# Decoder step: sample keys turned in place, GpSimd's gathers and pair sums put in another order

## The chip, the cores and the metric

One core of one Trainium2 chip runs the whole program. The metric is device microseconds of one execution; lower is better. The kernel before took 1275.4 us (median of 3 runs, 1269.09 to 1276.86).

## The reference, cut to what matters

One inference step of a one-layer decoder runs over a prompt (512 tokens) and over 8 sample sequences of 4 tokens each. All arithmetic here is float32. The change touches only the attention of the samples, which for one sequence ("batch" b in the kernel) is:

```
# cmp_past, slc_past: 4096 cached tokens each, (2, 2 heads, 64) per token, through a page table
kc, vc = compress_blocks(cat(cmp_past, kv_c))      # two-layer MLP over overlapping blocks of 32
p_c = masked_softmax(q . kc);   o_c = p_c . vc
imp = p_c.sum(heads) @ overlap_matrix              # 65 blocks of 64 tokens
idx = top_k(imp + 1e4 * forced, 16)                # blocks that the second branch may see
p_s = masked_softmax(q . slc_keys[idx]);  o_s = p_s . slc_values[idx]
p_w = masked_softmax(q . win_keys);       o_w = p_w . win_values
o = g0 * o_c + g1 * o_s + g2 * o_w
```

The kernel does not gather the chosen blocks: it scores all 4096 cached keys and adds a large negative number where a block was not chosen.

## The kernel before, in words

The program has five hand-written instruction streams (TensorE, VectorE, ScalarE, GpSimd, SyncE) that wait for each other by semaphores; nothing reorders them. The sample attention is the loop over 8 batches between 398 and 738 us of the span.

**Three big buffers** of 4 MB (`bufs`: creg, ringreg, sreg) go round. Batch b has its compression rows in `cmp_buf(b)` = bufs[2b % 3] and its selection rows (keys and values) in `slc_rows(b)` = bufs[(2b+1) % 3]. So `cmp_buf(b+1)` is the buffer of `slc_rows(b-1)`, and `slc_rows(b+1)` is that of `cmp_buf(b)`.

**GpSimd** fills them: `cmp_load(b)` (L647) issues 8 indirect gathers of 512 KB, `slc_load(b)` (L654) one of 4 MB, all on one software queue. For each batch it also adds 8 pairs of turned rows (`pair_sums_of`, L676, one for each quarter k of the MLP's first layer) and multiplies twice in the GELU of the values (L687 and L690, for batch b-1). Two sums of the MLP's weights (L674) are made once, ahead of batch 0. In the loop of batch b, after the 8 pair sums, it waits for `pv_done` (the last product with the values of b-1), issues the 8 gathers of b+1, waits for `sc_s` (the scores of batch b) and issues the selection gather of b+1.

**VectorE** turns 32x32 blocks: `turn_in(b, k)` (L2167) the compression rows, 8 for each batch, the first of which waits for all 8 gathers; the fifth waits until TensorE has used the first (a ring of four). `keys_in(b, a)` (L2182) turns the keys of the selection rows, 4 pieces, and of the window, a fifth, into `key_tiles(b)`, which lies in the used-up `cmp_buf(b)`. Between these stand, for b-1: `chosen` (top 16), `masked`, `maxima` (ends at L2254), and the closing rows.

**TensorE** in batch b: `outer` and `inner` (two products for each quarter k; `inner` needs the pair sum of k), then `cmp_values(b-1)`, then `outer`(4), `tail_turned(b-1)` (transposes at L1152, after ScalarE's exponentials at L1604), `outer`(5), `inner`(4), `inner`(5), `tail_values(b-1)` (sets `pv_done`), `cmp_keys`, `outer`(6), `inner`(6), `cmp_scores`, `block_scores(b)`, `outer`(7), `inner`(7), `importance(b)`. All go through the helper at L367.

`block_scores(b)` computes 64 products of 32x32 weights with 288 columns (256 of the selection keys and 32 of the window keys), 16 tiles of the array side by side. The trace shows two instructions for each float32 product, so 128.

**SyncE** loads the window rows of b (512 KB, and two pieces of 2 KB) when `pv_done` has reached b, the same point at which GpSimd may gather for b+1.

Of the kernel before, what the change touches and what calls it, by code (L numbers as in the profile page):

```python
# [21 lines left out]
LP = 512  # L22
# [62 lines left out]
def build(nc, a, out):  # L85
# [4 lines left out]
    with ExitStack() as ctx:  # L90
# [163 lines left out]
        def cmp_buf(b):  # L254
            return bufs[2 * b % 3]
# [6 lines left out]

        def key_tiles(b):
            return cmp_buf(b)[:, 0:4 * QG * KW].rearrange("p (k a n) -> p k a n", k=4, a=QG)
        WBF = RS[:, SPAN * KVW:SPAN * KVW + 4 * KVW]
# [235 lines left out]
        def _(pool):  # L501
# [63 lines left out]

            nc.gpsimd.memset(rmask, 1.0).then_inc(sem("rmask"), 1)
            pool.wait_ge(sem("rmask"), 1)
            nc.gpsimd.memset(rmask[:, 0:LP].rearrange("p (c i) -> p c i", i=CH)[:, :, 0:1], 0.0).then_inc(sem("rmask"), 1)
            pool.wait_ge(sem("rmask"), 2)
            nc.gpsimd.memset(rmask[:, LP:NT].rearrange("p (c i) -> p c i", i=DS)[:, :, 0:1], 0.0).then_inc(sem("rmask"), 1)  # L570

# [74 lines left out]

            def cmp_load(b):  # L647

                for n in range(8):
                    nc.gpsimd.indirect_dma_start(out=cmp_buf(b)[:, n * XB:(n + 1) * XB], out_offset=None, in_=cmp_table,  # L650
                                                 in_offset=bass.IndirectOffsetOnAxis(ap=idxc[:, n // 4, n % 4, b:b + 1], axis=0)
                                                 ).then_inc(sem(f"cmp_in{b % 2}"), 16)

            def slc_load(b):  # L654

                nc.gpsimd.indirect_dma_start(out=bufs[(2 * b + 1) % 3], out_offset=None, in_=a["slc"],
                                             in_offset=bass.IndirectOffsetOnAxis(ap=idx[:, b:b + 1], axis=0)
                                             ).then_inc(sem("slc_in"), 16)

# [10 lines left out]
            pool.wait_ge(sem("zs"), 8)  # L670
            slc_load(0)
            pool.wait_ge(sem("s0_in"), 16 * 33)
            for c in range(2):
                nc.gpsimd.tensor_tensor(WS[:, c, :, :], W1[:, c, 0, :, :], W1[:, c, 1, :, :], ALU.add).then_inc(sem("w1_sum"), 1)  # L674

# [5 lines left out]

            for b in range(DB + 1):
                for k in range(NX if b < DB else 0):
                    pair_sums_of(NX * b + k)
                    if b and k == 4:
                        pool.wait_ge(sem("cmp_sq"), 2 * b)
                        nc.gpsimd.tensor_tensor(hgx, hgx, HXS[:, :, :], ALU.mult).then_inc(sem("cmp_poly"), 1)  # L687
                    if b and k == 5:
                        pool.wait_ge(sem("cmp_tanh"), 2 * b)
                        nc.gpsimd.tensor_tensor(hgx, hgx, HXS[:, :, :], ALU.mult).then_inc(sem("cmp_g"), 1)  # L690
                if b + 1 < DB:
                    if b:
                        pool.wait_ge(sem("pv_done"), b)
                    cmp_load(b + 1)
                    pool.wait_ge(sem("sc_s"), b + 1)
                    slc_load(b + 1)
# [18 lines left out]
        def _(pe):  # L715
# [427 lines left out]
            def group(a_):  # L1143

                return slice(a_ * ROWS, (a_ + 1) * ROWS)
# [63 lines left out]
            def block_scores(b):  # L1209

                kt = key_tiles(b)
                if b:
                    pe.wait_ge(sem("pt_ev"), b * 3)
                    pe.wait_ge(sem("o_ev"), b * 2)
                pe.wait_ge(sem("kt_t"), b * 5 + 5)
                for k in range(4):
                    for i in range(4):
                        for a_ in range(QG):
                            matmul(PS[group(a_), sc_banks[i], 0:KW], qb[group(i), k, :], kt[group(i), k, a_, :], k == 0, k == 3)
                matmul(PS[:, 7, KW:KW + 2 * DS], q4, knew[:, :, :].rearrange("p a q -> p (a q)"), True, True).then_inc(sem("sc_s"), 1)  # L1220
# [565 lines left out]
        def _(dve):  # L1786
# [192 lines left out]
            link(nc.vector.tensor_tensor(LA[:, :, :], LA[:, :, :], DM[:, :, :], ALU.subtract))  # L1979
            dve.wait_ge(sem("rmask"), 3)  # L1980
            for h in range(2):
# [188 lines left out]
            def keys_in(b, a_):  # L2170

                kt = key_tiles(b)
                if a_ < QG:
                    if a_ == 0:
                        dve.wait_ge(sem("slc_in"), 16 * b + 16)
                    out = kt[:, :, a_, 0:8 * 32].rearrange("p k (t n) -> p t k n", t=8)
                    src = slc_rows(b)[:, 8 * a_:8 * a_ + 8, 0, :].rearrange("p t (k d) -> p t k d", k=4)
                else:
                    dve.wait_ge(sem("win_in"), 48 * b + 48)
                    out = kt[:, :, :, 8 * 32:KW].rearrange("p k a n -> p a k n")  # L2180
                    src = WBV[:, :, 0, :].rearrange("p t (k d) -> p t k d", k=4)
                nc.vector.transpose(out, src).then_inc(sem("kt_t"), 1)  # L2182

# [392 lines left out]
```

## Time and profile before

| | |
|---|---|
| median of 3 runs | 1275.4 us (1269.09 to 1276.86) |
| the profiled execution | 1275.87 us, its span 1274.1 us |
| TensorE matmul busy | 1142.2 us (90%), 7702 instructions |
| VectorE busy | 705.5 us (55%) |
| GpSimd busy | 287.5 us (23%) |
| ScalarE busy | 286.3 us (22%) |
| software DMA queue (all gathers) | 69.38 MB, 14.1% of 16 engines' span |
| chain that ended last | PE 70%, DVE 11%, POOL 6%, DMA 6%, issue 3%, ACT 3% |
| granted TensorE clock, mean | 0.937 |

The span leaves out 1.8 us of the execution's own time. A busy TensorE is not TensorE at its peak. The chain is the work that ended last, followed backward; of the sample loop it says who released whom. Idle time of an engine that does not bound costs nothing.

### The profile page before, as it was taken

Reading aid. Unit: us, or ns where it says so; the run is one execution under the profiler, and the core shown is the slowest. Engines: PE = TensorE matmul, PEld = TensorE weight load, DVE = VectorE, ACT = ScalarE, POOL = GpSimd, SP = SyncE. Lnnn points to the kernel's source line nnn. Section 1 sums busy time; section 2 is a strip of 40 time slices with the busy share of each in tenths; the row PEclk is TensorE's granted clock in tenths of the full one; section 3 lists DMA queues with packets and bytes.
Section 4 is the critical chain, followed back from the end, with each engine's and each line's share of the span. In section 5 each row is a group of like instructions: output and inputs, shape, how many; then the busy total and the mean of one; then the engine's idle time right before and its main releaser. Section 6 shows DMA issues by size and latency. Waiting matters only on the chain.

```text
span 1274.1 us, 19365 instructions
## 1 busy us (share of the span) xinstructions
PE 1142.2 (90%) x7702; PEld 895.0 (70%) x7702; DVE 705.5 (55%) x1544; ACT 286.3 (22%) x727; POOL 287.5 (23%) x333
## 2 busy tenths in 40 slices
PE   6899999786998779779777999899999999999996
PEld 3577776654766567557655778678887888888884
DVE  3753431896785658556745844654546454472345
ACT  2111110633662122222212221322111111100004
POOL 7200000245345544554454400200002000000000
PEclk8799999877999898889889899999999999999998
DMA  7634332237003643663475321512222121212201
GB/s 277 262 142 172 150 133 71 87 140 203 2 2 149 265 180 125 258 274 109 180 280 197 122 113 46 220 66 72 94 69 96 66 99 56 98 62 91 92 1 70
DMA packets 36840, 165.30 MB, mean 130 GB/s; under 512 B 4969, under 2 KB 15817, under 8 KB 27609
## 3 DMA queue, kind: packets, MB, share of 16 engines
q1 hardware_dynamic: 25304, 94.78, 20.4%
q0 software_dynamic: 11312, 69.38, 14.1%
q8 instruction: 55, 0.90, 0.3%
q14 instruction: 25, 0.20, 0.1%
q10 hardware_dynamic: 144, 0.04, 0.0%
HBM read 158.84 MB, written 9.24 MB: 132 GB/s over the span
## 4 chain that ended last, share of the span: by engine, by line
PE 70%; DVE 11%; POOL 6%; DMA 6%; issue 3%; ACT 3%; SPq 0%; ACTq 0%; DVEq 0%; POOLq 0%
PE PS L367 69%; DVE zreg L2167 2%; DMA sreg<-in_cmp_dram,idxc 2%; POOL creg L650 2%; POOL sreg L650 2%; DMA ringreg<-in_cmp_dram,idxc 1%; DMA creg<-in_cmp_dram,idxc 1%; POOL ringreg L650 1%; DVE pmx L2251 1%; ACT zreg L1604 1%; PE PS L1152 1%; DVE zreg L2241 1%; DVE smx L2249 1%; DMA ptc<-in_ptab_dram 1%; POOL ptc L519 1%
## 5 line engine op out<-in xcount | busy, mean ns | idle before, releaser
L367 PE MATMUL PS<-zreg,w 128*128 128x256 f32 (+1 forms) x544 | 148.7, 434 | 51.0 <-DVE zreg L2167 50.6
L367 PEld LDWEIGHTS PS<-zreg,w 128*128 128x128 f32 (+1 forms) x544 | 111.2, 216 | 76.2 <-issue 57.8
L367 PE MATMUL PS<-creg,ringreg 128*128 128x272 f32 (+1 forms) x564 | 146.3, 404 | 4.2 <-ACT creg L1476 3.5
L367 PE MATMUL PS<-mixreg,w 128*128 128x272 f32 (+1 forms) x596 | 139.5, 386 | 9.9 <-DVE mixreg L2032 4.2
L367 PEld LDWEIGHTS PS<-mixreg,w 128*128 128x128 f32 x596 | 110.3, 195 | 32.0 <-issue 8.3
L367 PE MATMUL PS<-mixreg,ringreg 128*128 128x272 f32 (+1 forms) x532 | 131.0, 399 | 1.1 <-DVE sreg L2399 1.0
L367 PEld LDWEIGHTS PS<-creg,ringreg 128*128 128x128 f32 (+1 forms) x564 | 105.5, 189 | 34.7 <-issue 10.7
L367 PEld LDWEIGHTS PS<-mixreg,ringreg 128*128 128x128 f32 (+1 forms) x532 | 98.9, 189 | 23.6 <-issue 1.5
L680 POOL TENSOR_TENSOR zreg<-zreg 128x512 f32<-128x512 f32 x64 | 83.2, 1319 | 107.0 <-DVE zreg L2167 107.0
L367 PE MATMUL PS<-zreg 128*128 128x256 f32 (+4 forms) x320 | 91.2, 408 | 4.5 <-DVE ringreg L2109 2.8
L367 PE MATMUL PS<-mixreg,sreg 128*128 128x272 f32 x352 | 87.8, 397 | 0.0
L367 PEld LDWEIGHTS PS<-mixreg,sreg 128*128 128x128 f32 x352 | 66.7, 192 | 13.3
L367 PEld LDWEIGHTS PS<-zreg 128*128 128x128 f32 (+1 forms) x320 | 58.9, 193 | 15.8 <-issue 3.7
L367 PE MATMUL PS<-sreg,ringreg 128*128 128x128 f32 (+2 forms) x488 | 55.2, 309 | 7.6 <-POOL sreg L668 6.4
L367 PEld LDWEIGHTS PS<-sreg,ringreg 128*128 128x128 f32 (+2 forms) x488 | 46.9, 189 | 17.9 <-POOL sreg L668 9.1
L668 POOL TENSOR_SCALAR sreg<-ident,ringreg 128x128 f32<-128x128 f32 x64 | 37.8, 602 | 52.5 <-DVE ringreg L2130 49.8
L2167 DVE STREAM_TRANSPOSE zreg<-sreg 128x1024 f32<-128x1024 f32 x24 | 28.7, 1225 | 33.3 <-DMA sreg<-in_cmp_dram,idxc 31.1
L367 PE MATMUL PS<-zreg,sreg 128*128 128x272 f32 (+1 forms) x192 | 44.0, 446 | 1.2 <-ACT zreg L1569 1.2
L2167 DVE STREAM_TRANSPOSE zreg<-creg 128x1024 f32<-128x1024 f32 x24 | 28.7, 1226 | 28.6 <-DMA creg<-in_cmp_dram,idxc 22.4
L367 PE MATMUL PS<-creg,w 128*128 128x272 f32 x176 | 43.9, 392 | 0.0
L367 PEld LDWEIGHTS PS<-zreg,sreg 128*128 128x128 f32 (+1 forms) x192 | 33.9, 188 | 9.1 <-ACT zreg L1569 1.4
L2468 DVE TENSOR_TENSOR creg<-creg,PS 128x272 f32<-128x272 f32 x17 | 7.4, 436 | 57.6 <-PE PS L367 57.5
(403 smaller groups left out, 1781.7 us busy)
## 6 DMA issues: line engine op xcount, KB each, us to landing
ringreg<-in_w_ada_dram SPq DMA_DIRECT2D x24, 1024.0 KB, 6.5
ringreg<-in_w_f_dram SPq DMA_DIRECT2D x22, 1024.0 KB, 4.8
ringreg<-in_w_in_dram SPq DMA_DIRECT2D x11, 1024.0 KB, 4.9
ringreg<-in_w_f_dram SPq DMA_DIRECT2D x8, 704.0 KB, 4.3
creg<-in_w_f_dram SPq DMA_DIRECT2D x8, 704.0 KB, 6.6
sreg<-in_win_dram SPq DMA_DIRECT2D x8, 512.0 KB
ringreg<-in_w_o_dram SPq DMA_DIRECT2D x4, 1024.0 KB, 9.9
out_dram<-in_win_dram SPq DMA_DIRECT2D x1, 4064.0 KB
```

The source lines that it names most:

```text
L367: return nc.tensor.matmul(o, lhsT, rhs, start=start, stop=stop, **kw)
L519: pool.dma_start(ptc[i * 32:(i + 1) * 32, s, :], a["ptab"][8 * s:8 * s + 8, :].unsqueeze(1).to_broadcast([8, 4, DB])).then_inc(sem("consts ...
L650: nc.gpsimd.indirect_dma_start(out=cmp_buf(b)[:, n * XB:(n + 1) * XB], out_offset=None, in_=cmp_table, in_offset=bass.IndirectOffsetOnAxis ...
L668: nc.gpsimd.tensor_scalar(DG[t % 2][:, q, :], ident[:, :], pst[:, t % 2, 3, q:q + 1], None, ALU.mult).then_inc(sem("nsa_p"), 1)
L680: nc.gpsimd.tensor_tensor(row_sums(n).rearrange("p (x n) -> p x n", x=4), x[:, :, 0, :], x[:, :, 1, :], ALU.add).then_inc(sem("seg_sum"), 1)
L1152: last = nc.tensor.transpose(PS[:, pt_banks[n // 4], (n % 4) * P:(n % 4 + 1) * P], PSC[:, c:c + P], ident[:, :])
L1604: nc.scalar.activation(v, v, ACT.Exp, bias=smx[:, 1, q:q + 1], accum_out=smx[:, 2, q:q + 1]).then_inc(sem("sc_exp"), 1)
L2167: nc.vector.transpose(turned_rows(n).rearrange("p (x s r) -> p s x r", x=4, s=8), cmp_rows(b)[:, :, q, c, :].rearrange("p s (x d) -> p s x ...
L2241: nc.vector.tensor_tensor(slc[:, i], PS[:, sc_banks[i], 0:8 * 32].rearrange("p (t j e) -> p t j e", t=8, e=2), spen[:, 16 * i:16 * i + 16] ...
L2249: link(nc.vector.tensor_reduce(smx[:, 0, 1:2], PSC[:, C_XS:C_XS + DS + SQW], AX.X, ALU.max))
L2251: link(nc.vector.tensor_copy(pmx[:, :, n:n + 1], smx[n * ROWS:(n + 1) * ROWS, 0, 0:2].unsqueeze(2)))
L2468: nc.vector.tensor_tensor(o, x, y, ALU.add).then_inc(sem("blk_sum"), 1)
```

## The change

The keys are turned in place, in the selection and window buffers; `key_tiles` is gone. TensorE reads them there, which makes `block_scores` two groups: 64 products with 256 columns, then 64 with 32 columns (the window). GpSimd: the wait for `sc_s` goes; the two GELU products of batch b-1 both stand ahead of pair sum 4; the wait for `pv_done` and the first four gathers of b+1 stand after pair sum 6, the other four and the selection gather after pair sum 7. In batch 0 the gathers of batch 1 go out in pairs after pair sums 0 to 3, and the second weight sum goes after pair sum 2. The semaphore of the selection gather is split by the parity of b, and one semaphore name is merged into another. VectorE's order is as before.

```
-        def key_tiles(b):
-            return cmp_buf(b)[:, 0:4 * QG * KW].rearrange("p (k a n) -> p k a n", k=4, a=QG)
+        def key_rows(b, a_, k):
+            return slc_rows(b)[:, 8 * a_:8 * a_ + 8, 0, 32 * k:32 * k + 32]
...
-            for b in range(DB + 1):
-                for k in range(NX if b < DB else 0):
-                    pair_sums_of(NX * b + k)
+            for b in range(DB):
+                for k in range(NX):
                     if b and k == 4:
                         pool.wait_ge(sem("cmp_sq"), 2 * b)
                         nc.gpsimd.tensor_tensor(hgx, hgx, HXS[:, :, :], ALU.mult).then_inc(sem("cmp_poly"), 1)
-                    if b and k == 5:
                         pool.wait_ge(sem("cmp_tanh"), 2 * b)
                         nc.gpsimd.tensor_tensor(hgx, hgx, HXS[:, :, :], ALU.mult).then_inc(sem("cmp_g"), 1)
+                    pair_sums_of(NX * b + k)
+                    if b == 0 and k < 4:
+                        cmp_load(1, (2 * k, 2 * k + 1))
+                        if k == 2:
+                            weight_sum(1)
+                    if 0 < b < DB - 1 and k >= 6:
+                        if k == 6:
+                            pool.wait_ge(sem("pv_done"), b)
+                        cmp_load(b + 1, range(4 * (k - 6), 4 * (k - 5)))
                 if b + 1 < DB:
-                    if b:
-                        pool.wait_ge(sem("pv_done"), b)
-                    cmp_load(b + 1)
-                    pool.wait_ge(sem("sc_s"), b + 1)
                     slc_load(b + 1)
...
-                            matmul(PS[group(a_), sc_banks[i], 0:KW], qb[group(i), k, :], kt[group(i), k, a_, :], k == 0, k == 3)
+                            matmul(PS[group(a_), sc_banks[i], 0:8 * 32].rearrange("p (t n) -> p t n", t=8), qb[group(i), k, :],
+                                   key_rows(b, a_, k)[group(i)], k == 0, k == 3)
+                for k in range(4):
+                    for i in range(4):
+                        for a_ in range(QG):
+                            matmul(PS[group(a_), sc_banks[i], 8 * 32:KW], qb[group(i), k, :], WBV[group(i), a_, 0, 32 * k:32 * k + 32],
+                                   k == 0, k == 3)
...
-                    out = kt[:, :, a_, 0:8 * 32].rearrange("p k (t n) -> p t k n", t=8)
-                    src = slc_rows(b)[:, 8 * a_:8 * a_ + 8, 0, :].rearrange("p t (k d) -> p t k d", k=4)
+                    keys = slc_rows(b)[:, 8 * a_:8 * a_ + 8, 0, :]
                 else:
                     dve.wait_ge(sem("win_in"), 48 * b + 48)
-                    out = kt[:, :, :, 8 * 32:KW].rearrange("p k a n -> p a k n")
-                    src = WBV[:, :, 0, :].rearrange("p t (k d) -> p t k d", k=4)
-                nc.vector.transpose(out, src).then_inc(sem("kt_t"), 1)
+                    keys = WBV[:, :, 0, :]
+                nc.vector.transpose(keys, keys).then_inc(sem("kt_t"), 1)
```

## Rows read from the trace of the kernel before

**Rows 1.** Windows, one batch turn: length, busy (instructions) of PE, PEld, DVE, ACT, POOL; clock; DMA.

```profile
478.12:522.41 44.29, 36.16 (x339) 28.02 (x339) 28.01 (x63) 10.77 (x31) 21.39 (x19) 0.89 0.52 200
```

**Rows 2.** Chain that ended last, in order of time (start, length, what), batch 2.

```profile
515.12 7.27 DMA creg<-in_cmp_dram,idxc
```

**Rows 3.** Timeline of GpSimd, batch 2: start, length, instruction, idle before and its releaser.

```profile
498.83 1.63 POOL L680 TENSOR_TENSOR zreg<-zreg 128x512 f32<-128x512 f32 x1 [0.96 <-DVE zreg L2167]
506.35 0.98 POOL L650 DMA_INDIRECT creg<-in_cmp_dram,idxc  x1 [5.88 <-PE PS L367]
...
516.37 0.94 POOL L656 DMA_INDIRECT ringreg<-in_slc_dram,idx  x1 [0.30 <-issue]
```

**Rows 4.** Timeline of VectorE, batch 2.

```profile
478.12 4.62 DVE L2167 STREAM_TRANSPOSE zreg<-ringreg 128x1024 f32<-128x1024 f32 x4 [10.50 <-DMA ringreg<-in_cmp_dram,idxc]
...
487.08 1.25 DVE L2167 STREAM_TRANSPOSE zreg<-ringreg 128x1024 f32<-128x1024 f32 x1 [0.79 <-PE PS L367]
...
494.50 0.73 DVE L2254 TENSOR_SCALAR smx<-rmx 32x2 f32<-32x2 f32 x4
...
522.41 1.25 DVE L2167 STREAM_TRANSPOSE zreg<-creg 128x1024 f32<-128x1024 f32 x1 [10.89 <-DMA creg<-in_cmp_dram,idxc]
```

**Rows 5.** Windows, batch 2 to 3: columns as in rows 1 (last two: DMA share, GB/s).

```profile
506.00:512.00 6.00, 5.67 (x106) 4.02 (x104) 3.56 (x8) 1.29 (x5) 4.43 (x5) 1.00 0.82 251
512.00:518.00 6.00, 5.05 (x77) 3.46 (x57) 0.00 (x0) 1.49 (x7) 4.09 (x5) 1.00 0.97 362
...
520.00:522.00 2.00, 0.00 (x0) 0.00 (x0) 0.00 (x0) 0.00 (x0) 0.00 (x0) 0.50 1.33 567
```

**Rows 6.** Timeline of TensorE and its weight loads, batch 2.

```profile
479.51 6.60 PE L367 MATMUL PS<-zreg,w 128*128 128x256 f32 x16 [6.56 <-DVE zreg L2167]
490.26 1.89 PE L367 MATMUL PS<-zreg,w 128*128 128x256 f32 x8
493.74 1.10 PE L367 MATMUL PS<-w,zreg 128*128 128x64 f32 x8 [0.72 <-POOL zreg L690]
496.95 1.20 PE L1152 MATMUL PS<-ident,zreg 128*128 128x128 f32 x9 [0.33 <-ACT zreg L1604]
510.19 2.69 PEld L367 LDWEIGHTS PS<-ringreg,zreg 32*32 32x32 f32 x128 [0.79 <-issue]
510.22 3.20 PE L367 MATMUL PS<-ringreg,zreg 32*32 32x288 f32 x128 [0.33 <-DVE ringreg L2182]
516.36 0.69 PE L367 MATMUL PS<-zreg,rsum 32*128 32x256 f32 x2
```

**Rows 7.** Groups by line, VectorE: count, busy us, mean ns, idle before.

```profile
L2182 DVE STREAM_TRANSPOSE sreg<-creg 128x1024 f32<-128x1024 f32 x12 | 14.5, 1226 | 0.1
```

**Rows 8.** Timeline, batch 0 and the start of batch 1, three engines.

```profile
398.82 4.68 POOL L674 TENSOR_TENSOR zreg<-w 128x1024 f32<-128x1024 f32 x2
403.46 7.39 POOL L680 TENSOR_TENSOR zreg<-zreg 128x512 f32<-128x512 f32 x6
411.28 1.03 PE L367 MATMUL PS<-zreg 128*128 128x256 f32 x4
426.50 0.94 POOL L650 DMA_INDIRECT sreg<-in_cmp_dram,idxc  x1 [0.30 <-issue]
427.98 0.69 PE L367 MATMUL PS<-zreg,rsum 32*128 32x256 f32 x2
434.31 4.62 DVE L2167 STREAM_TRANSPOSE zreg<-sreg 128x1024 f32<-128x1024 f32 x4 [10.78 <-DMA sreg<-in_cmp_dram,idxc]
443.00 1.25 DVE L2167 STREAM_TRANSPOSE zreg<-sreg 128x1024 f32<-128x1024 f32 x1 [0.51 <-PE PS L367]
```

**Rows 9.** Windows around the start of batch 0, columns as in rows 1.

```profile
396.20:399.60 3.40, 0.09 (x2) 0.00 (x0) 2.96 (x11) 0.95 (x5) 1.77 (x2) 1.00 0.28 81
...
401.00:403.00 2.00, 2.00 (x6) 1.58 (x5) 1.87 (x2) 0.00 (x0) 2.00 (x2) 0.50 1.04 344
```

**Rows 10.** Timeline of TensorE, batch 7.

```profile
731.95 2.96 PE L367 MATMUL PS<-sreg,zreg 32*32 32x288 f32 x128 [0.29 <-DVE sreg L2182]
```

More of the change, by code:

```diff
@@ L564, in _ @@
             pool.wait_ge(sem("pool_consts"), 2)
[L566 to L570, printed above, removed]
+            nc.gpsimd.memset(rmask, 1.0).then_inc(sem("pool_consts"), 1)
+            pool.wait_ge(sem("pool_consts"), 3)
+            nc.gpsimd.memset(rmask[:, 0:LP].rearrange("p (c i) -> p c i", i=CH)[:, :, 0:1], 0.0).then_inc(sem("pool_consts"), 1)
+            pool.wait_ge(sem("pool_consts"), 4)
+            nc.gpsimd.memset(rmask[:, LP:NT].rearrange("p (c i) -> p c i", i=DS)[:, :, 0:1], 0.0).then_inc(sem("pool_consts"), 1)
             us = U[:, :, LP:NT].rearrange("p (a k) (b q) -> p a k b q", a=2, q=DS)
@@ L645, in _, with cmp_load @@
             cmp_table = a["cmp"].rearrange("n (q x) -> (n q) x", x=XB)
-            def cmp_load(b):
-                for n in range(8):
+            def cmp_load(b, slots=range(8)):
+                for n in slots:
                     nc.gpsimd.indirect_dma_start(out=cmp_buf(b)[:, n * XB:(n + 1) * XB], out_offset=None, in_=cmp_table,
@@ L657, in slc_load @@
                                              in_offset=bass.IndirectOffsetOnAxis(ap=idx[:, b:b + 1], axis=0)
-                                             ).then_inc(sem("slc_in"), 16)
+                                             ).then_inc(sem(f"slc_in{b % 2}"), 16)
             pool.wait_ge(sem("idx"), 4)
@@ L671, in _, with weight_sum @@
             slc_load(0)
+            def weight_sum(c):
+                nc.gpsimd.tensor_tensor(WS[:, c, :, :], W1[:, c, 0, :, :], W1[:, c, 1, :, :], ALU.add).then_inc(sem("w1_sum"), 1)
             pool.wait_ge(sem("s0_in"), 16 * 33)
-            for c in range(2):
-                nc.gpsimd.tensor_tensor(WS[:, c, :, :], W1[:, c, 0, :, :], W1[:, c, 1, :, :], ALU.add).then_inc(sem("w1_sum"), 1)
+            weight_sum(0)
             def pair_sums_of(n):
@@ L1209, in block_scores @@
             def block_scores(b):
-                kt = key_tiles(b)
                 if b:
@@ L1979, in _ @@
             link(nc.vector.tensor_tensor(LA[:, :, :], LA[:, :, :], DM[:, :, :], ALU.subtract))
-            dve.wait_ge(sem("rmask"), 3)
+            dve.wait_ge(sem("pool_consts"), 5)
             for h in range(2):
@@ L2170, in keys_in @@
             def keys_in(b, a_):
-                kt = key_tiles(b)
                 if a_ < QG:
                     if a_ == 0:
-                        dve.wait_ge(sem("slc_in"), 16 * b + 16)
-                    out = kt[:, :, a_, 0:8 * 32].rearrange("p k (t n) -> p t k n", t=8)
-                    src = slc_rows(b)[:, 8 * a_:8 * a_ + 8, 0, :].rearrange("p t (k d) -> p t k d", k=4)
+                        dve.wait_ge(sem(f"slc_in{b % 2}"), 16 * (b // 2 + 1))
+                    keys = slc_rows(b)[:, 8 * a_:8 * a_ + 8, 0, :]
                 else:
                     dve.wait_ge(sem("win_in"), 48 * b + 48)
-                    out = kt[:, :, :, 8 * 32:KW].rearrange("p k a n -> p a k n")
-                    src = WBV[:, :, 0, :].rearrange("p t (k d) -> p t k d", k=4)
-                nc.vector.transpose(out, src).then_inc(sem("kt_t"), 1)
+                    keys = WBV[:, :, 0, :]
+                nc.vector.transpose(keys, keys).then_inc(sem("kt_t"), 1)
             def hidden_in(b, c):
```

## The prediction, made before the result

> **What bounds the kernel now.** The page's shares come first: TensorE is busy 90% of the span and makes 70% of the chain, so an edit elsewhere counts only where TensorE waits. The windows by batch show where that is: one turn of the sample loop takes 44.29 us, in which TensorE works 36.16 us [rows 1].
>
> Then the chain of waits, followed through one turn [rows 2]: TensorE's closing products of the batch before, GpSimd's gathers, the landing of the last gather, the first turning on VectorE. So the turn is a closed loop. The timelines give its links. The first turning starts at 478.12, the closing maxima end at 494.50 + 0.73 = 495.23, with one wait of 0.79 us for TensorE on the way [rows 4]; ScalarE's exponentials release the transposes at 496.95 [rows 6]; GpSimd, which has finished its last pair sum at 500.46, stands 5.88 us for the last product and issues from 506.35 [rows 3]. The ninth issue follows at once at 516.37: the wait for the scores, which the change removes, cost nothing here. The last gather, issued from 515.12, is down at 522.4, where VectorE has waited 10.89 us [rows 2, 4]. TensorE has been done since 516.36 + 0.69 = 517.05 and waits some 6.5 us in a turn [rows 6].
>
> What the reader should take from this: a gather for b+1 cannot be issued before `pv_done`, since its buffer holds the values of b-1, and the change keeps that dependence. Turning keys in place frees the other buffer, the one whose wait was free.
>
> **The change, part by part.**
>
> *Keys in place.* As many turnings as before with as many elements, 1226 ns each [rows 7]. No row shows one in place, or TensorE reading pieces of 32 elements 1 KB apart; the nearest rows are these same instructions, and I take no difference. If a turning took twice as long, the two behind the closing rows would push block_scores by some 2 us; the cover is TensorE's wait of 6.5 us.
>
> *Two groups in block_scores.* Now 128 instructions take 3.20 us, 25 ns each, and their weight loads 2.69 us, 21 ns each [rows 6]. 128 more are added, with 32 columns; the first 128 go from 288 to 256. The weight loads do not depend on the columns, so by them the addition is 2.7 us; by the rate per instruction it is 3.2 us. If the columns set the time, 32/288 of 3.20 us is 0.36 us added and as much saved: zero, the lower bound. I take 3.2 us, because that many instructions in a row ran at that rate. The Trainium skill, "TensorE: Matmul & The Clock Gate", section "Back-to-back issue gap", gives a floor of about 25 ns between starts for 1 to 64 columns, which speaks against splitting a group; the 25 ns of the row agree, and by that rule too the sum has 3.2 us, against zero by columns.
>
> In turns 1 to 6 this lies beside the gather: importance ends at 517.05 + 3.2 = 520.25 instead, and the next product waits for the first turning anyway, until 522.41 + 1.39 = 523.8 (479.51 - 478.12 is the 1.39 [rows 4, 6]). Cost there 0; the cover is 6.5 us, of which 3.3 us are left. In batch 7 nothing is gathered. Block_scores starts at 731.95 as soon as its keys are turned, and the rest of the batch and the output projection stand behind it on TensorE [rows 10], so the whole **+3.2 us** moves the end.
>
> *The pair sum between the gathers.* Pair sum 7 (1.23 us in a row of six, 7.39/6 [rows 8]; up to 1.63 us [rows 3]) now stands between gather 4 and gather 5, so gathers 5 to 8 and the selection gather are issued 1.2 to 1.6 us later. What matters is whether the queue runs dry. By 512 GpSimd had issued more than four gathers, 2.1 MB; from 506 to 512 the DMA moved 6 us x 251 GB/s = 1.5 MB, of which 0.5 MB was the window [rows 5]. So 1.1 MB are left, at the 362 GB/s of the next window 3 us of work, more than the pair sum. I take 0; bounds 0 and +1.6 us a turn, six turns. Late next is the DMA itself, its share 0.97 [rows 5]. The later pair sum holds `inner`(7), which ended as importance began, at 516.36 [rows 6], and now ends 3.2 us after that; the sum is there by 513.
>
> *GELU products ahead of pair sum 4.* TensorE's 0.72 us wait for L690 before `cmp_values` [rows 6] goes. Late next are ScalarE's exponentials, which already release the transposes 0.33 us after TensorE is ready [rows 6] and hang on VectorE's 17 us of work since the landing. Pair sum 4 comes later by at most two products and a tanh, but `inner`(4) stands behind those transposes. Worth 0.
>
> *Batch 0.* GpSimd's order there is: one weight sum 2.34 us (4.68/2), pair sums 0 to 3 at 1.23 us, six gathers at 1.24 us (0.94 and the 0.30 us between issues), the other weight sum. Pair sum 3 ends at 398.82 + 2.34 + 4.92 + 7.44 + 2.34 = 415.9; before, 403.46 + 4.92 = 408.4, and TensorE ended `inner`(3) at 412.31 [rows 8]. That is now 416.9, 4.6 us later, and pushes ScalarE's hidden rows, the four late turnings, the keys and block_scores by as much. Importance, which ended at 428.67, ends at 428.67 + 4.6 + 3.2 = 436.5. The gathers of batch 1 are all issued by 418.3 instead of 427.4 [rows 8], so VectorE can turn at 428 instead of 434.3. But TensorE, which began batch 1 at 434.31 + 1.39 = 435.7, is busy until 436.5: the wait for the gather has become a wait for TensorE. In exchange it arrives warm and need not run its first products at the half clock that a turn shows (16 instructions in 6.60 us against 8 in 1.89 us [rows 6]). The first `inner` of batch 1 then ends about 436.5 + 3.8 + 0.9 = 441.2 where the fifth turning started at 443.0 before [rows 8]: 1.8 us gained; if the gap at 413 to 416 costs the clock, 1 us lost. I take **-1.0 us**.
>
> *The clock.* From 520 to 522, with TensorE idle since 517.05, the granted clock is 0.50 [rows 5], the 1.2 GHz level, and the next 16 instructions run at it. With 3.2 us more work the idle shrinks to 3.3 us. The one gap of that size in the rows, 396.2 to 399.6, was followed by 0.50 too [rows 9]. So I take no gain; the bound is VectorE's wait of 0.79 us a turn, which would go if the clock held: 6 x 0.79 = 4.7 us.
>
> *Semaphore names, second weight sum.* Renaming adds no instruction; the weight sum is in the batch 0 sum.
>
> **Sum** against the profiled execution's own 1275.87 us: +3.2 - 1.0 = 1278.1. That execution stands 0.5 us above the median, so **1277.5 us**.
>
> **The rivals.** (a) The forecast, chance 0.50: nothing in the closed loop moves, the ends add 2 us.
>
> (b) The clock holds in the shorter gap; the 0.79 us wait goes in six turns: 1277.5 - 4.7 = 1273 us. For it: the half clock after the 3.3 us gap was shorter than after 6.5 us. Against: it came. Chance 0.20.
>
> (c) Block_scores costs nothing more: batch 7 adds 0, and batch 1 starts 3.2 us sooner with VectorE in time, -4.2 us where the forecast has +2.2: 1277.5 - 6.4 = 1271 us. Against it: weight loads of 21 ns each. Chance 0.08. With (b) besides, 1267 us.
>
> (d) Slower: the landing follows the issue. Where the queue is dry by the time the fifth gather is issued, each of six turns grows by 1.2 to 1.6 us, 7.4 to 9.8 us: 1285 to 1287 us, and to 1289 with batch 0 at its worse end. It decides from the point where four gathers and the window are moved in under the 6.3 us from 506.35 to 512.6. For it: in the first 6 us only 251 GB/s moved, at a share of 0.82 [rows 5]. Against: 1.1 MB outstanding. Chance 0.11. The Trainium skill, "DMA: Bandwidth & Descriptors", section "Anatomy of one DMA — SWDGE (gpsimd) path", puts one transfer at about 2 us plus its bytes at 436 GB/s, 3.2 us for 512 KB as an estimate; by it the landing would follow the last issue. The trace shows 7.27 us [rows 2], so here there is a queue.
>
> (e) TensorE becomes the bound of the turn: if pieces 1 KB apart stream at half speed, block_scores takes 12.8 us, 9.6 more, against 6.5 us of cover: 3.1 us in six turns and 9.6 at the end, some +28: 1302 us. No row speaks for it. Chance 0.05.
>
> **How the numbers follow.** Two measurements of this kernel can be told apart from about 1%, 12.8 us: below 1262.6 is faster, above 1288.2 slower. (a), (b), (c) and half of (d) lie within, (e) and the far half of (d) are slower: 0.05 + 0.06 = 0.11. Faster would need a gain in the loop that no row offers, such as gathers that land sooner: 0.06. The rest, 0.83, is no change. The range reaches from (b) with (c), 1267, to the end of (d), 1288.
>
> **What would show it.** Right: block_scores as two groups of 128 instructions, about 6.4 us together; turns 2 to 6 still about 44.3 us, with GpSimd released by TensorE at L650 and VectorE by the gather; TensorE's idle at the first turning 3.3 us and still the half clock after it; in batch 1, TensorE and not the gather as VectorE's last releaser. Wrong: turns 1.3 us longer with the last gather landing later after `pv_done` (d), or shorter with the clock at 1.00 throughout (b); a second group of 0.4 us (c). A turn below 43 us would mean that the closed loop was not what set it.

## The result, and the profile after

After the change the kernel takes 1284.35 us (median of 8 runs, 1278.2 to 1287.97), before 1270.72 us (8 runs); the ratio is 1.0099, 95% interval [1.0074, 1.0124]. So it became 1% slower, at the edge of what was called no change; 1277.5 us had been forecast. The profiled execution took 1280.65 us, 4.8 more than that of before. The medians differ by 13.6 us: executions of one kernel lie 8 to 10 us apart, and the one profiled was among the longer of before and the shorter of after. The traces account for 4.8 us; where the rest lies, no trace shows.

The sample loop tells where. From the copy into `zS`, with which VectorE begins the loop, to the last `importance`, four stretches (us, from the timelines, each rounded by itself; kernels with a number are the experiments below):

| kernel | to block_scores 0 | on to block_scores 1 | on to block_scores 7 | to the end | loop |
|---|---|---|---|---|---|
| before | 24.7 | 44.4 | 265.6 | 6.6 | 341.3 |
| after | 32.1 | 42.2 | 261.8 | 12.9 | 349.1 |
| 1 no second group | 32.1 | 33.8 | 257.8 | 6.4 | 330.0 |
| 2 one group | 35.0 | 33.3 | 257.6 | 6.6 | 332.5 |
| 3 keys alone | 24.7 | 43.0 | 262.6 | 13.1 | 343.4 |
| 4 batch 0 as before | 24.7 | 42.4 | 266.7 | 14.4 | 348.2 |
| 5 second group late | 32.1 | 36.4 | 260.1 | 8.5 | 337.1 |
| 6 products ahead alone | 24.7 | 41.8 | 257.8 | 6.6 | 330.8 |
| 7 and three gathers early | 24.7 | 37.8 | 258.4 | 6.6 | 327.5 |
| 8 two groups from key tiles | 24.7 | 43.2 | 262.1 | 14.6 | 344.6 |
| 9 eight gathers early | 25.6 | 35.1 | 256.4 | 6.6 | 323.7 |
| 10 half second group | 32.1 | 34.6 | 258.4 | 6.9 | 331.9 |

After against before, taken before rounding: +7.4, -2.1, -3.8, +6.3, in all +7.8 us (the profiled execution after had 2.9 us less ahead of the loop). None of the four is what was forecast.

TensorE's timeline after, batch 2, answers to [rows 6]:

```profile
512.99 3.61 PE L367 MATMUL PS<-sreg,zreg 32*32 32x256 f32 x207 [0.32 <-DVE sreg L2190]
520.27 0.87 PE L367 MATMUL PS<-sreg,zreg 32*32 32x32 f32 x49 [3.67 <-issue]
521.07 0.59 PE L367 MATMUL PS<-knew,qbd 128*128 128x8 f32 x2
521.52 3.76 PE L367 MATMUL PS<-zreg,w 128*128 128x256 f32 x8
525.07 1.80 PE L367 MATMUL PS<-zreg 128*128 128x256 f32 x4
526.80 0.69 PE L367 MATMUL PS<-zreg,rsum 32*128 32x256 f32 x2
527.91 3.69 PE L367 MATMUL PS<-zreg,w 128*128 128x256 f32 x16 [0.42 <-DVE zreg L2178]
```

The view merges both groups: 207 instructions run in 3.61 us, then TensorE stands for 3.67 us, and nothing that the profile shows holds it ("issue"). Such a wait stands inside the second group in all eight batches, 2.1 to 4.6 us long; before had none. The products behind it, `outer`(7) and `inner`(7), take 3.76 and 1.80 us; before, in the same batch, they took

```profile
513.59 1.97 PE L367 MATMUL PS<-zreg,w 128*128 128x256 f32 x8
515.40 1.03 PE L367 MATMUL PS<-zreg 128*128 128x256 f32 x4
```

From block_scores to the end of `importance` it is 14.50 us, where it was 6.83 (517.05 - 510.22).

The windows (columns as in rows 1) give the clock; the first line answers to [rows 1], the last two to [rows 5]:

```profile
482.36:526.52 44.16, 36.28 (x465) 29.11 (x465) 28.31 (x63) 9.12 (x24) 21.07 (x19) 0.92 0.53 202
...
520.00:527.00 7.00, 6.73 (x64) 5.22 (x64) 0.48 (x1) 0.09 (x1) 0.93 (x1) 0.53 1.07 413
527.50:530.00 2.50, 2.08 (x10) 1.88 (x11) 2.50 (x4) 1.08 (x6) 2.15 (x2) 1.00 0.97 419
```

Behind the wait the granted clock is 0.53, about the 1.2 GHz level; at the first turning, where it was 0.50 before, it is now 1.00, with TensorE at work up to 0.42 us before its next product.

What TensorE waits for is hinted at by the DMA queues. The page's queue of instructions after (packets, MB, share):

```profile
q8 instruction: 64, 1.05, 0.3%
```

the same queue in the window from 517 to 519, inside the wait:

```profile
q8 instruction: 1, 0.02, 2.8%
```

and on the page before:

```profile
q8 instruction: 55, 0.90, 0.3%
```

The program has 2048 instructions more (21413 against 19365), and nine more packets of 16 KB came. By the trace's packet records each of the eight waits ends 1.3 to 1.6 us after such a packet has landed. The place of the wait fits: in batches 0 to 7 it comes before the 254th, 167th, 208th, 249th, 162nd, 203rd, 244th and 157th of the 256 matmuls, each time 41 further, less 128 where that would pass the end of the group, and in 3, 4 and 8 it comes at the same eight places. So such places lie 128 matmuls apart, which with their weight loads is 256 instructions; by this spacing two fall into the 256 matmuls of a batch, and TensorE waits at the second. In the 128 matmuls of before there was one. The Trainium skill, "Runtime: NRT & Kernel Launch", section "Instruction fetch mechanics", has an engine's instructions refilled in blocks of 16 KiB, 256 instructions each, and the fetch mostly hidden; the size agrees with the trace, the hiding does not hold here.

VectorE and GpSimd, same batch. Before, two copies stood beside each other in time; VectorE, then GpSimd:

```profile
492.57 1.70 DVE L2251 COPY pmx<-smx 32x2 f32<-32x2 f32 x4
...
492.42 1.26 POOL L690 TENSOR_TENSOR zreg<-zreg,hxs 128x512 f32<-128x512 f32 x1
```

After, VectorE (answering to [rows 4]), then GpSimd:

```profile
482.36 4.62 DVE L2178 STREAM_TRANSPOSE zreg<-ringreg 128x1024 f32<-128x1024 f32 x4 [11.69 <-DMA ringreg<-in_cmp_dram,idxc]
...
490.84 1.25 DVE L2178 STREAM_TRANSPOSE zreg<-ringreg 128x1024 f32<-128x1024 f32 x1
...
496.33 0.73 DVE L2259 COPY pmx<-smx 32x2 f32<-32x2 f32 x4
...
492.16 1.27 POOL L691 TENSOR_TENSOR zreg<-zreg,hxs 128x512 f32<-128x512 f32 x1 [1.40 <-ACT zreg L1663]
```

The four copies of `maxima` fell from 1.70 to 0.73 us, since the product is over by then, and the fifth turning no longer waits for TensorE in batches 2 to 7.

Batch 0 after, GpSimd, VectorE and TensorE, answers to [rows 8]:

```profile
411.45 1.27 POOL L683 TENSOR_TENSOR zreg<-zreg 128x512 f32<-128x512 f32 x1
...
415.10 4.95 POOL L683 TENSOR_TENSOR zreg<-zreg 128x512 f32<-128x512 f32 x4
...
417.12 3.48 DVE L2204 SCALAR_TENSOR_TENSOR zreg<-zreg,hxs 128x512 f32<-128x512 f32 x1
...
434.93 0.32 PE L367 MATMUL PS<-sreg,zreg 32*32 32x32 f32 x3 [4.55 <-issue]
...
441.13 1.25 DVE L2178 STREAM_TRANSPOSE zreg<-sreg 128x1024 f32<-128x1024 f32 x1 [9.76 <-PE PS L367]
```

and the same VectorE instruction before:

```profile
415.52 0.65 DVE L2196 SCALAR_TENSOR_TENSOR zreg<-zreg,hxs 128x512 f32<-128x512 f32 x1
```

It now takes 3.48 us instead of 0.65: it ends at 420.60, 0.55 us after GpSimd's row of four pair sums (420.05).

Batch 7 after, on TensorE, answers to [rows 10]:

```profile
737.02 1.04 PE L367 MATMUL PS<-sreg,zreg 32*32 32x32 f32 x100 [3.60 <-issue]
...
742.69 0.69 PE L367 MATMUL PS<-zreg,rsum 32*128 32x256 f32 x2
```

The turnings in place, by line, answer to [rows 7] and take what the others took:

```profile
L2190 DVE STREAM_TRANSPOSE creg<-creg 128x1024 f32<-128x1024 f32 x12 | 14.5, 1226 | 0.1
```

### The profile page after: what moved, and what is told of

It is laid out like the page before. It is cut to its first block, busy times and chain, and to the rows that moved or that the text cites. A ratio compares the mean times of both kernels' runs of the same rounds, so it can differ in the third digit from the quotient of the medians.

```text
span 1278.9 us, 21413 instructions
## 1 busy us (share of the span) xinstructions
PE 1154.3 (90%) x8726; PEld 907.5 (71%) x8726; DVE 707.2 (55%) x1544; ACT 286.6 (22%) x727; POOL 286.6 (22%) x333
## 4 chain that ended last, share of the span: by engine, by line
PE 65%; DVE 14%; POOL 8%; DMA 5%; issue 4%; ACT 3%; SPq 0%; ACTq 0%; DVEq 0%; POOLq 0%
PE PS L367 64%; DVE zreg L2178 4%; POOL creg L650 2%; POOL sreg L650 1%; DMA ringreg<-in_cmp_dram,idxc 1%; DMA creg<-in_cmp_dram,idxc 1%; POOL ringreg L650 1%; POOL zreg L683 1%; DMA sreg<-in_cmp_dram,idxc 1%; ACT zreg L1615 1%; PE PS L1158 1%; DVE zreg L2249 1%; DMA ptc<-in_ptab_dram 1%; DVE smx L2257 1%; POOL ptc L519 1%
## 5 line engine op out<-in xcount | busy, mean ns | idle before, releaser
L367 PEld LDWEIGHTS PS<-zreg,w 128*128 128x128 f32 (+1 forms) x544 | 108.3, 210 | 34.5 <-issue 16.6
L367 PE MATMUL PS<-zreg 128*128 128x256 f32 (+4 forms) x320 | 96.3, 426 | 10.8 <-POOL zreg L683 4.1
L367 PEld LDWEIGHTS PS<-zreg 128*128 128x128 f32 (+1 forms) x320 | 62.1, 204 | 25.8 <-POOL zreg L683 5.3
L367 PEld LDWEIGHTS PS<-sreg,ringreg 128*128 128x128 f32 (+2 forms) x488 | 46.9, 189 | 17.9 <-POOL sreg L668 8.9
L367 PE MATMUL PS<-sreg,zreg 32*32 32x32 f32 (+2 forms) x1472 | 29.3, 249 | 24.8 <-issue 23.9
L2178 DVE STREAM_TRANSPOSE zreg<-sreg 128x1024 f32<-128x1024 f32 x24 | 28.8, 1226 | 30.0 <-DMA sreg<-in_cmp_dram,idxc 19.9
L367 PEld LDWEIGHTS PS<-sreg,zreg 32*32 32x32 f32 (+1 forms) x1472 | 22.1, 108 | 31.7 <-issue 29.5
L2178 DVE STREAM_TRANSPOSE zreg<-creg 128x1024 f32<-128x1024 f32 x24 | 28.7, 1226 | 28.2 <-DMA creg<-in_cmp_dram,idxc 22.4
```

Source lines behind the costliest of these rows:

```text
L367: return nc.tensor.matmul(o, lhsT, rhs, start=start, stop=stop, **kw)
L2178: nc.vector.transpose(turned_rows(n).rearrange("p (x s r) -> p s x r", x=4, s=8), cmp_rows(b)[:, :, q, c, :].rearrange("p s (x d) -> p s x ...
```

## The experiments

The theory: the second group makes TensorE use up its instructions faster than they are fetched, and the half clock follows the wait; GpSimd's order by itself is a gain. The rivals: the reading of pieces 1 KB apart (or the turning in place) is what costs; the cost is in proportion to the instructions; GpSimd's order costs.

**1. No second group** (after, without the window's products; window scores are not computed).

```
-                for k in range(4):
-                    for i in range(4):
-                        for a_ in range(QG):
-                            matmul(PS[group(a_), sc_banks[i], 8 * 32:KW], qb[group(i), k, :], WBV[...], k == 0, k == 3)
```

> The changed kernel without the second group of block_scores: the 64 products (128 instructions) of the window keys are left out, so the window scores of the samples are not computed; everything else stands. Theory F (TensorE runs out of fetched instructions: 256 short instructions in a row are used up faster than they arrive, and each batch then waits 2.1 to 4.6 us with no releaser in the trace): the wait marked issue in block_scores is gone in all 8 batches, block_scores start to importance end in batch 7 goes from 12.9 us back to about 6.6 us, batch 0 likewise, and the time falls by 8 to 14 us to 1270 to 1276 us. Rival W (the cost is the array's own 25 ns for each added instruction): only 3.2 us at the end and 3.2 us in batch 0 go, 1278 us, and a wait of 2 us or more stays. Rival O (GpSimd's order in batch 0 is the whole cost): no change, 1284 us.

Measured: 1263.88 us, ratio to before 0.9945 [0.9918, 0.9973], less than the 1270 to 1276 us expected. No issue wait, and 6.4 to 6.9 us from block_scores to the end of `importance`, as before the change. The keys are still turned in place and read there, and neither shows a price; the second group costs after about 20 us.

**2. One group** (after, with the key tiles and the wait for `sc_s` restored; GpSimd's new order kept).

```
-        def key_rows(b, a_, k):
+        def key_tiles(b):
...
-                            matmul(PS[...], qb[group(i), k, :], key_rows(b, a_, k)[group(i)], k == 0, k == 3)
+                            matmul(PS[group(a_), sc_banks[i], 0:KW], qb[group(i), k, :], kt[group(i), k, a_, :], k == 0, k == 3)
```

> The changed kernel with the keys turned into key tiles again and block_scores as one group of 128 instructions with 288 columns; the selection gather waits for the scores again; GpSimd's new order is kept. Theory F: no wait marked issue in block_scores; the last batch as before; batch 1 begins with TensorE ready at about 433 us after the 4.6 us delay of batch 0, 2 to 5 us ahead of the kernel before; 1265 to 1271 us. Rival O: as slow as the changed kernel, 1280 to 1285 us, since the order is all still there.

Measured: 1266.29 us, 0.9944 [0.9923, 0.9964]. GpSimd's new order is a gain when the second group is away. From the first gather to the next first turning it takes 16.0 to 16.5 us, as in before (16.0 to 16.5): the pair sum between the gathers costs nothing. Block_scores 0 comes 2.9 us later than after: the products ahead of it (`cmp_keys`, `outer`(6), `inner`(6)) took 4.83 and 1.81 us where after has 2.58 and 1.03, at a granted clock of 0.50, behind a wait of 3.30 us for VectorE (1.61 us in after).

**3. Keys alone** (before, with keys in place and two groups; GpSimd as before).

```
+                            matmul(PS[...], qb[group(i), k, :], key_rows(b, a_, k)[group(i)], k == 0, k == 3)
+                for k in range(4): ... matmul(PS[group(a_), sc_banks[i], 8 * 32:KW], qb[group(i), k, :], WBV[...], k == 0, k == 3)
```

> The kernel before with the keys turned in place and block_scores in two groups, nothing else: GpSimd's order, waits and gathers as before. Theory F: the wait marked issue is there in every batch, about 2 to 4 us; the last batch costs 6.3 us more; in batches 1 to 6 it hides in TensorE's wait of 6.5 us for the gather; 1272 to 1278 us. Rival O: 1271 us, no change. Rival W: 1274 us with no wait marked issue.

Measured: 1278.67 us, 1.006 [1.0037, 1.0082], just above the range expected. Issue waits of 2.7 to 4.4 us in every batch. Here the cover of the turns works: the stretch of six turns is even 3.0 us shorter than before. TensorE runs the first 16 products of every turn in 3.7 us, at the full clock, and the fifth turning waits for it 0.4 us in six turns together instead of 4.9. The +6.5 us at the end are not covered.

**4. Batch 0 as before** (after, with gathers of batch 1 and the second weight sum of batch 0 where they were).

```
+            weight_sum(1)
...
-                    if b == 0 and k < 4:
-                        cmp_load(1, (2 * k, 2 * k + 1))
-                        if k == 2:
-                            weight_sum(1)
+                    if b == 0 and k == 7:
+                        cmp_load(1)
```

> The changed kernel with batch 0 as before: both weight sums ahead of the pair sums and the 8 gathers of batch 1 after all of them; the rest of the change stands. If the delayed pair sums of batch 0 together with the longer block_scores make TensorE the bound of batch 1: the first turning of batch 2 comes 4 to 7 us sooner after the loop's start and the time falls to 1276 to 1281 us. Rival (batch 0 costs nothing, all is in the batches): 1284 us.

Measured: 1278.31 us, 1.0042 [1.002, 1.0064]. VectorE's instruction of batch 0 is at 0.65 us again and block_scores 0 at 24.7 us:

```profile
410.86 0.65 DVE L2203 SCALAR_TENSOR_TENSOR zreg<-zreg,hxs 128x512 f32<-128x512 f32 x1
```

So the new batch 0 costs the changed kernel 6 us by the medians; the first turning of batch 2 comes 9.0 us sooner after the loop's start, more than expected. In the profiled execution, a long one for this kernel, most of that is lost again: the six turns are 4.9 us longer than after's, since from the first turning to the first gather four of five (batches 2 to 6) take 28.2 to 29.9 us (after 26.5 to 26.8). In batch 2 TensorE's clock falls a second time there, where after has 1.97 us for the same products:

```profile
490.77 3.66 PE L367 MATMUL PS<-zreg,w 128*128 128x256 f32 x8
```

Why it falls in this kernel and not in that one was not settled.

**5. Second group late** (after, the same instructions with the second group behind `outer`(7) and `inner`(7)).

```
+            def window_scores(b):
...
                     inner(b, 4 * c + 3)
+                    if c:
+                        window_scores(b)
```

> The changed kernel with its second group (128 instructions with 32 columns) moved behind the products of the last quarter, outer(7) and inner(7); the same instructions in another order. If the wait inside the second group is a wait for instructions that are fetched while 256 short ones are used up in 6 us, the 3 us of long products between the two groups give the fetch time: the issue wait of 2.1 to 4.6 us shrinks below 1.5 us, the time from block_scores to the end of importance falls from 13 to 15 us to 10 to 11 us, and the kernel takes 1276 to 1281 us. Rival: the wait is tied to the number of short instructions or to the second group itself, wherever it stands: the issue wait stays at 2 us or more, 12 us or more to importance, 1284 us.

Measured: 1273.17 us against 1272.98 before, 1.0009 [0.9992, 1.0026]; 11 us below after, more than expected. TensorE, batch 2, and the second group of batch 3:

```profile
510.08 2.75 PE L367 MATMUL PS<-sreg,zreg 32*32 32x256 f32 x128 [0.26 <-DVE sreg L2195]
512.76 1.99 PE L367 MATMUL PS<-zreg,w 128*128 128x256 f32 x8
514.59 1.03 PE L367 MATMUL PS<-zreg 128*128 128x256 f32 x4
515.55 0.97 PE L367 MATMUL PS<-sreg,zreg 32*32 32x32 f32 x67
517.23 0.72 PE L367 MATMUL PS<-sreg,zreg 32*32 32x32 f32 x61 [0.71 <-issue]
...
518.20 0.69 PE L367 MATMUL PS<-zreg,rsum 32*128 32x256 f32 x2
...
560.90 1.84 PE L367 MATMUL PS<-sreg,zreg 32*32 32x32 f32 x128
```

The issue waits are 0.2 to 1.1 us, it is 8.2 to 9.5 us to the end of `importance`, and the clock stays up until then. As many instructions are fetched as after (63 packets against 64): not the fetch costs, but standing still for it. The view also gives the group's own price: 2.75 us for 256 columns, and without a wait 1.84 us for the 128 instructions with 32 columns (batch 3), 14 ns each.

**6. Products ahead alone** (before, with both GELU products ahead of pair sum 4).

```
-                    pair_sums_of(NX * b + k)
                     if b and k == 4:
...
-                    if b and k == 5:
                         pool.wait_ge(sem("cmp_tanh"), 2 * b)
                         nc.gpsimd.tensor_tensor(hgx, hgx, HXS[:, :, :], ALU.mult).then_inc(sem("cmp_g"), 1)
+                    pair_sums_of(NX * b + k)
```

> The kernel before with one part of the change alone: both GELU products of GpSimd ahead of pair sum 4. If the maxima's copies on VectorE are held up by GpSimd's second product beside them, the copies fall from 370 to 157 ns each, a turn gets 0.8 to 1.0 us shorter, and the kernel takes 1263 to 1266 us. Rival, the prediction's 'worth 0': the copies get faster but something else releases what follows, 1270 us.

Measured: 1264.61 us, 0.9946 [0.9927, 0.9966]. The group of copies, count, busy us and mean ns:

```profile
L2250 DVE COPY pmx<-smx 32x2 f32<-32x2 f32 x32 | 5.0, 157 | 1.1
```

370 ns have become 157. From the first turning to the next first gather a turn takes 26.5 to 27.5 us instead of 27.7 to 28.4; the six turns are 7.9 us shorter, more than the 0.8 to 1.0 us a turn expected. The copies themselves are worth 1.70 - 0.73 us a turn, 5.8 us in six. The fifth turning also waits less for TensorE, 1.4 us in six turns instead of 4.9, as TensorE's first 16 products take 5.2 to 6.7 us instead of 6.3 to 6.7; why these got shorter was not followed up.

**7. Three gathers early** (6, and three gathers of batch 1 after pair sum 6 of batch 0).

```
                     pair_sums_of(NX * b + k)
+                    if b == 0 and k == 6:
+                        cmp_load(1, range(3))
...
-                    cmp_load(b + 1)
+                    cmp_load(b + 1, range(0 if b else 3, 8))
```

> The kernel before with the GELU products ahead of pair sum 4, and with three of batch 1's eight gathers issued after pair sum 6 of batch 0 and five after pair sum 7; one group in block_scores, keys in key tiles. If batch 1 starts when its last gather has landed, the three issues of 1.24 us each, taken off the end of GpSimd's work in batch 0, let batch 1 start up to 3.7 us sooner: 1260 to 1263 us. Rival: TensorE is still busy with batch 0 by then, or the landing follows the queue and not the issue: as the kernel with the products alone, 1264 us.

Measured: 1262.48 us, 0.9927 [0.9906, 0.9949]. Block_scores 1 comes 4.0 us sooner than in 6; VectorE still waits for the landing:

```profile
429.69 3.50 DVE L2168 STREAM_TRANSPOSE zreg<-sreg 128x1024 f32<-128x1024 f32 x3 [5.51 <-DMA sreg<-in_cmp_dram,idxc]
```

**8. Two groups from key tiles** (before, with the product split in 256 and 32 columns, nothing in place).

```
-                            matmul(PS[...], qb[group(i), k, :], kt[group(i), k, a_, :], k == 0, k == 3)
+                            matmul(PS[...], qb[group(i), k, :], kt[group(i), k, a_, 0:8 * 32], k == 0, k == 3)
+                for k in range(4): ... matmul(PS[...], qb[group(i), k, :], kt[group(i), k, a_, 8 * 32:KW], k == 0, k == 3)
```

> The kernel before with block_scores in two groups (256 and 32 columns), read from key tiles as before: 128 more instructions, and the keys not turned in place. If the cost of the two-group form is that of the instructions, it is as the kernel with the keys alone: an issue wait of 2.5 to 4.5 us in each batch, 12 to 15 us from block_scores to the end of importance, 1276 to 1280 us. Rival: the cost lies in reading pieces of 32 elements 1 KB apart, or in the turning in place: no issue wait, about 10 us to importance, 1270 to 1274 us.

Measured: 1280.65 us, 1.006 [1.0042, 1.0078], the same ratio as 3, just above the range expected. One of its three groups of these products (the end: idle before, releaser):

```profile
L367 PE MATMUL PS<-sreg,zreg 32*32 32x32 f32 (+2 forms) x960 | 20.1, 296 | 8.8 <-issue 7.7 <-DVE sreg L2186 1.1
```

The issue wait is there without a key in place, 1.9 to 4.1 us in every batch. The rival of the strided reading has fallen.

**9. Eight gathers early** (6, and all gathers of batch 1 ahead of pair sum 7 of batch 0).

```
                     pair_sums_of(NX * b + k)
+                    if b == 0 and k == 5:
+                        cmp_load(1, range(5))
+                    if b == 0 and k == 6:
+                        cmp_load(1, range(5, 8))
...
-                    cmp_load(b + 1)
+                    if b:
+                        cmp_load(b + 1)
```

> As the kernel with three gathers early, but all eight gathers of batch 1 ahead of pair sum 7 of batch 0: five after pair sum 5, three after pair sum 6. By the timeline of that kernel pair sum 6 ends near 419 and pair sum 7 near 424, before TensorE asks for them (421.0 and 427.7), and the last gather is issued 1.5 us sooner, the first 1.6 us sooner; batch 1 then starts at 427 to 428 instead of 429.7, and TensorE comes to it with less idle time: 1259 to 1262 us. Rival: pair sum 6 comes too late for the sixth quarter's product and block_scores of batch 0 moves back by 1 to 2 us, or the landing is set by the bytes in the queue: no gain against that kernel, 1262.5 to 1264 us.

Measured: 1255.92 us, 0.9887 [0.986, 0.9914], faster than both kernels and better than expected. VectorE, then TensorE:

```profile
424.25 4.63 DVE L2171 STREAM_TRANSPOSE zreg<-sreg 128x1024 f32<-128x1024 f32 x4 [2.73 <-DMA sreg<-in_cmp_dram,idxc]
...
425.85 0.69 PE L367 MATMUL PS<-zreg,rsum 32*128 32x256 f32 x2
426.47 3.72 PE L367 MATMUL PS<-zreg,w 128*128 128x256 f32 x16
```

The gathers land while TensorE is still at batch 0; it goes on without a gap, and its first 16 instructions take 3.72 us (6.60 in a turn of before [rows 6]). The loop is 17.6 us shorter than before's.

**10. Half of the second group** (after, with 64 of its 128 instructions; the window scores of half the tile rows are left out).

```
-                    for i in range(4):
+                    for i in range(2):
```

> The changed kernel with half of the second group: 64 instructions with 32 columns instead of 128; the window scores of half the tile rows are left out. If the added cost is a wait for the next block of instructions, it comes only when the 256 instructions and more of a batch's run outpace the fetch, and the run now ends before most of that wait: the time from block_scores to the end of importance falls by more than half of the 6.5 us between the full group (13 to 15) and none (6.6), to 7.5 to 9.5 us, and the kernel takes 1266 to 1271 us. Rival, a cost in proportion to the instructions: 10 to 10.5 us and 1273 to 1275 us.

Measured: 1265.2 us, 0.9956 [0.9937, 0.9975], just below what was expected. Batches 2 and 3 on TensorE:

```profile
502.20 3.60 PE L367 MATMUL PS<-sreg,zreg 32*32 32x256 f32 x192 [0.15 <-DVE sreg L2190]
505.73 0.39 PE L367 MATMUL PS<-knew,qbd 128*128 128x8 f32 x2
505.97 1.97 PE L367 MATMUL PS<-zreg,w 128*128 128x256 f32 x8
...
553.20 0.33 PE L367 MATMUL PS<-sreg,zreg 32*32 32x32 f32 x8 [2.42 <-issue]
553.46 0.59 PE L367 MATMUL PS<-knew,qbd 128*128 128x8 f32 x2
553.91 3.76 PE L367 MATMUL PS<-zreg,w 128*128 128x256 f32 x8
```

The wait is all or nothing: batches 3, 4 and 5 have one inside the group (2.4 to 3.1 us) and need about 13 us to the end of `importance`, the other five 6.9 to 7.8 us with no wait over 0.5 us. The group is the same in all eight batches, so the cost is not in proportion to its instructions; what differs is the place. The waits come before the 185th, 162nd and 139th matmul; by the spacing of 128 these three batches are the ones in which two places fall into the 192 matmuls, and the other five have one. The expectation (7.5 to 9.5 us) held two of the eight batches (7.8 us); the mean of the eight is at its upper end.

## Why the prediction came out as it did

The time lay in the range, and no change was the likeliest case; but that was luck, with errors of both signs. Of +2.2 us forecast for the loop +7.8 came, and three of the steps behind it were wrong. The base was high too: over eight runs before takes 1270.72 us, not the 1275.4 us of three, and between the medians of eight runs each 13.6 us came.

**Two groups: the step that failed.** The prediction took 128 more instructions at 25 ns, +3.2 us, hidden in turns 1 to 6 and paid at batch 7. The group's own price was smaller: 2.75 + 1.84 us in experiment 5, against 3.20 us for one group [rows 6], +1.4 us; the added instructions took 14 ns each, and the 25 ns, read off a row with 288 columns, were no floor. What was missing is the wait for instructions, 2.1 to 4.6 us, and the half clock behind it (in batch 2: 3.76 - 1.97 and 1.80 - 1.03 us, +2.6). In batch 2 that makes 1.4 + 3.7 + 2.6 = 7.7, and 14.50 - 6.83 = 7.7 was measured. Shown by experiments 1, 5, 8 and 10. At the end it costs 6.3 us. In the turns the cover held, though it was nearly used up: in batches 2 to 7 TensorE's idle time before a turn's first product fell from 5.9 to 7.6 us to 0 to 2.9 us (3.3 had been forecast), and the first turnings still waited for their gather, 9.8 to 11.7 us. The 4.2 us by which six turns of after stand above experiment 2 lie in the landing of the gathers: from the first gather to the first turning after took 5.1 us more in the sum. But between block_scores 0 and 1, where the new order had taken the gather out of the way and TensorE is the bound, there is no cover: 42.2 us against 33.3 and 33.8 us without the second group, 8.5 to 9 us lost. The prediction had seen that TensorE would be the last releaser there, which it is (9.76 us of waiting for PE), and charged the 3.2 us alone.

**Keys in place: right.** 1226 ns before and after, and no price for the pieces (experiments 1 and 8). Rival (e) fell.

**The pair sum between the gathers: right by experiments 2 and 4,** which issue in the new order and have 16.0 to 16.5 us from the first gather to the first turning, as before. In the changed kernel itself it was 16.2 to 17.9 us, up to 1.8 us longer than in before and 5.3 us longer in six turns; what held its transfers was not found. So a later landing, the sign of rival (d), came in part, but by 2 and 4 not through the pair sum, and that (d)'s 1285 us stands close to the 1284.35 us measured is chance.

**GELU products ahead: "worth 0" was wrong,** the second largest error, on the other side. The prediction asked only which wait ended last, and found ScalarE, which hangs on VectorE's 17 us of work. That this work itself had 1.0 us of collision in it stood in the same trace: four copies of 64 numbers took 1.70 us beside GpSimd's product. The reordering alone is worth 7.9 us in six turns, 5.8 us of it the copies, and 0.5% of the time. The Trainium skill, "SBUF — State Buffer", section "SBUF: two separate sides", gives VectorE and GpSimd a shared pair of ports, which for some of VectorE's instructions one of the two locks for a whole instruction; the trace agrees, with 370 against 157 ns, and with 3.48 against 0.65 us in batch 0, where VectorE stood for more than one GpSimd instruction, up to the end of their row.

**Batch 0: "-1.0 us" was wrong.** The delay of pair sum 3 was forecast as 4.6 us and came (`inner`(3) ends 4.5 us later in the loop); the 7.4 us to block_scores 0 are that and the 2.83 us by which the row of pair sums held up VectorE. The gain behind it (gathers that land in time) is real, as experiments 7 and 9 show, but the order of the change pays for it in the stretch ahead: experiment 9 gets it without touching pair sums 0 to 3.

**The clock: wrong in place.** No gain was taken; after, the first 16 products of a turn run at the full clock in six of seven turns (3.7 us; 5.4 in batch 5) and the fifth turning does not wait, as rival (b) had it. In experiments 3 and 8, which have it too, six turns are 3.0 and 3.5 us shorter than before's. The half clock moved behind the issue wait.

Of the signs named ahead, two groups of about 6.4 us together and the half clock still there at the first turning did not come; TensorE as last releaser in batch 1 did. Two turns came below 43 us (42.8), which was named as a sign against the closed loop. By the traces the loop stayed closed, each first turning of batches 2 to 7 released by its gather; what got shorter is the way from the first turning to the first gather, 26.5 to 26.8 us instead of 27.7 to 28.4.

## What to carry to other kernels

Before an instruction is split in two, count the instructions in the stretch and not only their time: where, as here, some 500 short ones would be used up within 5 us, put long work between them or expect the engine to stand. Before an edit on GpSimd is costed at nothing, look at what VectorE runs at the same moment and compare its duration with the same operation elsewhere. A reordering that frees an early transfer is worth the more, the less it delays what the critical engine needs first.

## What the runs showed of the hardware

TensorE can stand for its own instructions: 2.1 to 4.6 us in a stretch of 512 matmul and weight-load instructions, at places 256 instructions apart, ended 1.3 to 1.6 us after a packet of 16 KB had landed, and gone to 0.2 to 1.1 us where 3 us of long products stood in the middle. After each of these waits the clock was at its lower level (0.53 from 520 to 527 in batch 2) and 8 products took 3.4 to 3.8 us instead of 1.97; in batch 2 the slower products cost 2.6 us beside a wait of 3.7. A copy of 32x2 numbers took 157 ns by itself and 370 ns in the mean of the kernel where it met a GpSimd product; a scalar_tensor_tensor of 128x512 took 0.65 us by itself and 3.48 us beside a row of GpSimd's pair sums.
